# One TensorE operation for the logits of both heads of a query block

## What was changed

S1 is called once for the two heads of a query block, at hh = 0. Each piece is one TensorE operation that writes `lg[0]` for head 0 and `lg[1]` for head 1, with the matmuls of the two heads in alternation, and names all four halves of the two buffers as written. Two sigmoids follow, one for each head. The count that chose a buffer for each piece now moves with the projections alone.

```diff
@@ S1 @@
-                    sl_ = cnt["piece"] % NLB
-                    cnt["piece"] += 1
...
-                    lk = [("ps", "lg%da" % sl_), ("ps", "lg%db" % sl_)]
-
-                    def fqk(e, sl_=sl_, hs=hs, col0=col0, cb=cb, c0=c0, m=m, p_=p_):
+
+                    def fqk(e, col0=col0, cb=cb, c0=c0, m=m, p_=p_):
                         ins = None
+                        hsl = [slice(0, 64), slice(64, 128)]
+                        if p_ == 0:
+                            for hh in range(2):
+                                e.matmul(out=lg[hh][:, 0:128], lhsT=qT[cb][hsl[hh], col0:col0 + 128],
+                                         rhs=kT[cb][hsl[hh], c0:c0 + 128], start=True, stop=False)
+                            for hh in range(2):
+                                ins = e.matmul(out=lg[hh][:, 0:128], lhsT=identb[:, :], rhs=negmask[:, :], start=False, stop=True)
                         for sub in range((m + 511) // 512):
                             mm = min(512, m - sub * 512)
-                            lo_ = 0
-                            if p_ == 0 and sub == 0:
-                                e.matmul(out=lg[sl_][:, 0:128], lhsT=qT[cb][hs, col0:col0 + 128],
-                                         rhs=kT[cb][hs, c0:c0 + 128], start=True, stop=False)
-                                ins = e.matmul(out=lg[sl_][:, 0:128], lhsT=identb[:, :], rhs=negmask[:, :], start=False, stop=True)
-                                lo_ = 128
+                            lo_ = 128 if (p_ == 0 and sub == 0) else 0
                             if mm > lo_:
-                                ins = e.matmul(out=lg[sl_][:, sub * 512 + lo_: sub * 512 + mm], lhsT=qT[cb][hs, col0:col0 + 128],
-                                               rhs=kT[cb][hs, c0 + sub * 512 + lo_: c0 + sub * 512 + mm], start=True, stop=True)
+                                for hh in range(2):
+                                    ins = e.matmul(out=lg[hh][:, sub * 512 + lo_: sub * 512 + mm], lhsT=qT[cb][hsl[hh], col0:col0 + 128],
+                                                   rhs=kT[cb][hsl[hh], c0 + sub * 512 + lo_: c0 + sub * 512 + mm], start=True, stop=True)
                         return ins
...
+                    lk = [("ps", "lg0a"), ("ps", "lg0b"), ("ps", "lg1a"), ("ps", "lg1b")]
                     P.op("pe", fqk, reads=[("q", cb, qb // 4), "maskd", "identb"] + kk, writes=lk)
-                    P.op("act", lambda e, sl_=sl_, p_=p_, ib=ib, m=m: e.activation(
-                        out=PiX[ib][:, 1 + p_ * 1024: 1 + p_ * 1024 + m], in_=lg[sl_][:, 0:m], func=AF.Sigmoid, scale=-0.125),
-                        reads=lk, writes=[("pix", ib, p_)])
+                    for hh in range(2):
+                        ib = (n + hh) % NPIX
+                        P.op("act", lambda e, hh=hh, p_=p_, ib=ib, m=m: e.activation(
+                            out=PiX[ib][:, 1 + p_ * 1024: 1 + p_ * 1024 + m], in_=lg[hh][:, 0:m], func=AF.Sigmoid, scale=-0.125),
+                            reads=[("ps", "lg%da" % hh), ("ps", "lg%db" % hh)], writes=[("pix", ib, p_)])
@@ the loop over n @@
-                    S1(n)
+                    if hh == 0:
+                        S1(n)
```

More of the change, by code:

```diff
@@ L463, in S1 @@
             def S1(n):
-                c, qb, hh = items[n]
+                c, qb, _ = items[n]
                 cb = c % 2
@@ L467, in S1 @@
                 L = (NB - qb) * 128
-                ib = n % NPIX
-                hs = slice(hh * 64, (hh + 1) * 64)
                 npiece = (L + 1023) // 1024
                 for p_ in range(npiece):
-                    sl_ = cnt["piece"] % NLB
-                    cnt["piece"] += 1
                     c0 = col0 + p_ * 1024
                     m = min(1024, L - p_ * 1024)
-                    lk = [("ps", "lg%da" % sl_), ("ps", "lg%db" % sl_)]
-                    def fqk(e, sl_=sl_, hs=hs, col0=col0, cb=cb, c0=c0, m=m, p_=p_):
+                    def fqk(e, col0=col0, cb=cb, c0=c0, m=m, p_=p_):
```

## The program it belongs to

```python
SEQ, Q_BLOCK, SB_HEADS, SB_HEAD_DIM = 2048, 128, 16, 64

def _stick_breaking_attention(q, k, v):      # (B, S, H, Dh)
    ...
    for start in range(0, seq, Q_BLOCK):
        end = start + Q_BLOCK
        logits = jnp.einsum('bqhd,bkhd->bhqk', qf[:, start:end], kf[:, :end])
        ...
        mask = s_idx < t_idx
        log_not_beta = jnp.where(mask, jax.nn.log_sigmoid(-logits), 0.0)
        later = lax.cumsum(log_not_beta, axis=3, reverse=True) - log_not_beta
        weights = jnp.where(mask, jnp.exp(jax.nn.log_sigmoid(logits) + later), 0.0)
        outs.append(jnp.einsum('bhqk,bkhd->bqhd', weights, vf[:, :end]))
```

## Baseline

| | us |
|---|---|
| median of the 2 timed runs | 4134.92 |
| the timed runs | 4097.51 and 4172.34 |
| the profiled execution's own time | 3998.51 |
| its span, first to last instruction | 3996.9 |
| TensorE busy | 3243.5 (81%) |
| VectorE busy | 2166.2 (54%) |
| ScalarE busy | 1634.2 (41%) |
| GpSimd busy | 1625.7 (41%) |

### Profiler output for the unedited kernel

One profiled execution on the slowest core, in us unless ns is written; L12 is line 12 of the kernel. 1 busy time (PEld: TensorE's weight loads), 2 busy tenths in 40 slices (PEclk: granted clock), 3 DMA queues, 4 the chain that ended last, 5 costly groups with the idle time before them and its releaser, 6 DMA issues.

```text
span 3996.9 us, 63356 instructions; the slowest of 8 cores (3978.3 to 3996.9 us)
## 1 busy us (share of the span) xinstructions
PE 3243.5 (81%) x21184; PEld 1683.6 (42%) x21184; DVE 2166.2 (54%) x2017; ACT 1634.2 (41%) x2347; POOL 1625.7 (41%) x972
## 2 busy tenths in 40 slices
PE   2899998989898888785419999998989888887953
PEld 1645455545443333332116555554554333333421
DVE  6187787888411111734962777777783211117358
ACT  4166666667411111422332666666673111114123
POOL 4166666666410001542551666666563100015426
PEclk9998898998999999998759998988899999999977
DMA  3300000000331100244242000000003310002442
GB/s 96 38 9 9 7 9 9 9 4 1 30 33 13 11 0 0 22 40 113 84 119 30 10 9 9 9 7 9 4 2 35 32 11 8 1 0 22 40 124 90
DMA packets 203100, 111.17 MB, mean 28 GB/s; under 512 B 184836, under 2 KB 188932, under 8 KB 202790
## 3 DMA queue, kind: packets, MB, share of 16 engines
q0 software_dynamic: 187200, 50.34, 12.7%
q1 hardware_dynamic: 15590, 56.77, 4.3%
HBM read 140.65 MB, written 16.78 MB: 39 GB/s over the span
## 4 chain that ended last, share of the span: by engine, by line
PE 68%; DVE 12%; issue 10%; DMA 4%; ACT 4%; POOL 1%; DVEq 0%; ACTq 0%; SPq 0%; POOLq 0%
PE lg L307 12%; PE lg L435 9%; PE po L561 8%; PE pt L529 7%; PE lg L489 6%; PE lg L659 6%; PE po L659 5%; PE po L307 5%; PE lg L399 2%; PE lg L484 2%; PE lg L486 2%; DVE U L650 2%; DVE U L505 2%; DMA ws<-w_in 2%; ACT U L494 1%
## 5 line engine op out<-in xcount | busy, mean ns | idle before, releaser
L509 POOL TENSOR_TENSOR U<-U 128x1536 bf16<-128x1536 f32 (+15 forms) x512 | 1023.5, 1999 | 650.7 <-DVE U L505 498.9
L505 DVE TENSOR_TENSOR_SCAN U<-U,po 128x1536 f32<-128x1536 f32 (+15 forms) x512 | 1217.4, 2407 | 40.7 <-ACT U L494 38.0
L494 ACT ACTIVATE U<-lg 128x1024 f32<-128x1024 f32 (+7 forms) x768 | 570.9, 776 | 337.7 <-PE lg L489 291.5
L534 ACT ACTIVATE U<-pt 128x1024 bf16<-128x1024 bf16 (+7 forms) x768 | 568.2, 780 | 11.0 <-PE pt L529 9.7
L561 PE MATMUL po<-U,R 128*64 128x128 bf16 x4352 | 401.7, 230 | 85.8 <-DVE R L568 40.5
L435 PE MATMUL lg<-hT,ws 128*128 128x512 bf16 x1536 | 390.5, 403 | 19.1 <-DMA ws<-w_in 14.9
L489 PE MATMUL lg<-U 64*128 64x384 bf16 (+3 forms) x1248 | 346.7, 370 | 41.9 <-DVE U L445 28.7
L246 POOL DMA_DIRECT2D ws<-w_in x144 | 128.8, 899 | 602.2 <-PE lg L307 424.4
L307 PE MATMUL lg<-hT,ws 128*128 128x512 bf16 x1440 | 337.1, 385 | 32.4 <-DMA ws<-w_in 32.4
L529 PE MATMUL pt<-identb,U 128*128 128x128 bf16 x4352 | 358.3, 230 | 4.4 <-ACT U L534 3.3
L561 PEld LDWEIGHTS po<-U,R 128*64 128x64 bf16 x4352 | 282.3, 114 | 182.3 <-issue 140.4
(11 more groups left out here) (116 smaller groups left out, 3586.6 us busy)
## 6 DMA issues: line engine op xcount, KB each, us to landing
ws<-w_in POOLq DMA_DIRECT2D x144, 256.0 KB, 5.1
U<-x SPq DMA_DIRECT2D x64, 512.0 KB, 4.5
y<-R SPq DMA_DIRECT2D x32, 512.0 KB, 2.6
ws<-w_sb_proj POOLq DMA_DIRECT2D x16, 256.0 KB, 4.6
ws<-w_cv_proj POOLq DMA_DIRECT2D x16, 256.0 KB, 4.8
U<-w_out POOLq DMA_DIRECT2D x4, 1024.0 KB, 16.9
U<-ln_in_g SPq DMA_DIRECT2D x4, 512.0 KB, 4.8
U<-ln_in_b SPq DMA_DIRECT2D x4, 512.0 KB, 7.6
```

The costliest lines, as they stand in the source:

```text
L494: P.op("act", lambda e, sl_=sl_, p_=p_, ib=ib, m=m: e.activation(out=PiX[ib][:, 1 + p_ * 1024: 1 + p_ * 1024 + m], in_=lg[sl_][:, 0:m], fu ...
L505: P.op("dve", lambda e, ib=ib, L=L, zb=zb: e.tensor_tensor_scan(out=PiX[ib][:, 1:L + 1], data0=PiX[ib][:, 1:L + 1], data1=zb, initial=1.0, ...
L509: P.op("pool", lambda e, ib=ib, iw=iw, L=L: e.tensor_tensor(out=wb[iw][:, 0:L], in0=PiX[ib][:, 0:L], in1=PiX[ib][:, 1:L + 1], op=ALU.subtr ...
L534: P.op("act", lambda e, gw=gw, gp_=gp_, nbg=nbg: e.activation(out=wT[gw][:, 0:nbg * 128], in_=pt[gp_][:, 0:nbg * 128], func=AF.Copy), read ...
```

## Forecast, written ahead of the run

TensorE was taken as scarce in attention, VectorE close behind. Per chunk 18 + 14 - 10.8 = 21 us, less up to 10 absorbed, leaves about 11; 16 x 11 = 176 us, from 4,135 to about 4,310 us, range 4,140 to 4,460.

## Timing with the edit

Change in run time: +17.5%.

The changed kernel takes 4,700.75 us (median of 11 runs), the kernel before 4,000.84 us (median of 10): 1.1748 times as long, with a 95% interval of 1.1733 to 1.1763. The change costs 700 us.

What follows compares the result with a forecast made beforehand.

Steps and rivals of the forecast that it cites:

- the two waits: One PE operation claims both lg buffers, adding waits for sigmoids, 18 us a chunk, and projection evictions, 14 us a chunk.
- Two sigmoids, 18 us a chunk: In eight two-piece query blocks, the second piece waits for both heads' first-piece sigmoids, about 2.3 us each: 18 us a chunk.
- 14 us a chunk: In twelve blocks projecting the next chunk into lg, logits always wait for its eviction: 8 x 1.4 + 4 x 0.8.
- Half of the wide matmuls' time, 10.8 us a chunk: The two heads' 78 wide logits matmuls run side by side on TensorE, saving half of 21.6 us a chunk.
- The 10 us in which it idles anyway absorb up to 10 us of this.: TensorE's existing idle time absorbs up to 10 of 21 us a chunk, mostly in the widest blocks; about 11 left.
- The strongest way to the other side: Attention: matmuls overlap and queued scans hide most of both waits; half of 173 us shows, 4,050 us; faster over 2%: 0.15.

## Looking back

### Why the prediction was wrong

It said slower, 4,310 us in a range to 4,460; the kernel takes 4,701 us. The direction and the two waits were right, the size was four times too small: 176 us of loss against 700. (The forecast also started from 4,135 us, 134 above the 4,001 that the kernel before takes, so the two times look closer than the two losses are.)

**The main cause, as measured.** A logits operation that writes all of both PSUM buffers can start only when every reader of both is done, and what is issued behind it on TensorE, transposes and value products, waits with it. TensorE's idle time before logits matmuls rose from 70.5 to 585 us, and part of the work after such waits runs at half clock, another 260 us. Reordering the same instructions, with the second piece and the projection issued later so that other work stands beside sigmoids and evictions, brought the time from 4,701 to 4,145 us. The joint claim is only part of it: with both heads' logits merely issued one after the other, each still its own operation on one buffer, the kernel already took 4,374 us, 377 of the 700 us; the joint claim adds 326, net of the overlap.

**The sum, term by term.** Forecast: waits of 18 + 14 us a chunk, 512 us in all, less 173 of gain and up to 160 absorbed. Measured: the idle time before the logits grew by 514.5 us, the gain was 229 us, nothing was absorbed, other waits grew by 101 us, and work at the slower clock took 260 us more: 514.5 - 229 + 101 + 260 = 647 of the 700 us. The new waits were sized well; what was wrong is what they do to the rest.

**"Two sigmoids, 18 us a chunk" for the second piece.** Right in mechanism and size: 16 x 18 = 288 us forecast, 308 us measured, 266 more than the idle time before the same matmuls in the kernel before. With the second piece alone issued later the wait fell to 79 us and the time to 4,429 and 4,479 us.

**"14 us a chunk" for the projection's eviction.** Right in mechanism, 224 us forecast; the idle time before the first logits matmul went from 28.6 to 277.1 us, 249 more. That the two agree so well is in part luck: only 14 of the 16 chunks make a projection, and a wait for VectorE's eviction is 1.9 us on average (219.1 us in 114 waits), not 1.4. Its effect on the end was underrated: with the projection alone issued later the kernel took 4,261 and 4,297 us.

**"Half of the wide matmuls' time, 10.8 us a chunk" as the gain.** The overlap is real. The wide matmuls fell from 346.7 to 211.8 us, 135 instead of the forecast 173; in the kernel with matmuls put into the waits, at a mean clock of 0.907, they took 182.0 us, 165 less, so part of the shortfall is the clock. But the first matmul and the mask, which the sum left out, fell by 94.5 us too. The gain was 229 us, more than forecast.

**"The 10 us in which it idles anyway absorb up to 10 us of this."** This step failed. It allowed 32 - 10 = 22 us of idle time more in a chunk; the engine's idle time went from 10.0 to 50.6 us, 40.6 more. The old idle time stood before other instructions in the same queue and took up nothing of the new waits. The waits before transposes and value products even rose from 90 to 193 us; the timeline has such a wait, 1.50 us, for a copy that stands behind a pair of sigmoids in ScalarE's queue. VectorE's scans could hide the waits only if they bounded the stage, and they did not: in the changed kernel VectorE waited 882.7 us for value products, 230.5 before.

**The clock was not in the sum at all.** This is the largest missing term. The windows view of the changed kernel around two such waits (the stretch, its length, the busy time of PE, PEld, DVE, ACT and POOL, the granted clock, DMA's share and GB/s):

```profile
846.11:849.90 3.79, 2.81 (x17) 1.05 (x16) 3.43 (x1) 0.60 (x1) 3.19 (x2) 1.00 0.06 5
849.90:852.33 2.43, 0.03 (x3) 0.03 (x1) 0.00 (x0) 1.94 (x2) 2.43 (x1) 1.00 0.00 0
852.33:856.41 4.08, 3.93 (x35) 3.17 (x35) 0.00 (x0) 3.02 (x4) 0.65 (x1) 0.58 0.00 0
856.41:859.50 3.09, 2.94 (x37) 2.14 (x36) 2.91 (x2) 1.83 (x2) 0.00 (x0) 1.00 0.02 5
862.40:865.09 2.69, 0.01 (x3) 0.03 (x1) 1.52 (x1) 1.94 (x2) 2.14 (x2) 0.63 0.01 3
865.09:869.30 4.21, 4.06 (x31) 3.05 (x32) 0.00 (x0) 2.75 (x4) 2.06 (x1) 0.50 0.00 0
```

TensorE is busy 0.03 of 2.43 us, and in the next 4.08 us the granted clock averages 0.58 of 2.4 GHz, that is mostly the 1.2 GHz level; then it is back at 1.00, and in the next such wait it falls again. The timeline of the same kernel has the price in like work, 15 transposes in each row:

```profile
852.71 1.69 PE L530 MATMUL pt<-identb,U 128*128 128x128 bf16 x15
...
856.41 1.01 PE L530 MATMUL pt<-identb,U 128*128 128x128 bf16 x15
```

Not every wait is followed by this. The same view behind a wait of 2.40 us that ended at 230.27 us:

```profile
230.65 1.01 PE L530 MATMUL pt<-identb,U 128*128 128x128 bf16 x15
...
233.76 1.60 PE L530 MATMUL pt<-identb,U 128*128 128x128 bf16 x15
```

Here the first 15 transposes still run at the full rate and the next 15 do not. Over the kernel the transposes, value products and projections, unchanged in number, rose from 1,150.5 to 1,410.0 us. The page of the Trainium skill titled TensorE: Matmul & The Clock Gate, section What's actually happening, says that "the default state is throttled, and activity releases the throttle"; the trace agrees, with 0.58 and 0.50 in the work right behind the two waits shown, and 1.00 in the stretch from 856.41 us, with busy work ahead of it. With matmuls that nothing reads put into the waits, the mean granted clock rose from 0.816 to 0.907 and the time fell from 4,701 to 4,533 us. So the slower clock is worth at least 167 us at the end, since that gain is net of the added matmuls.

**The strongest way to the other side**, that finished scans queued ahead hide the waits, did not happen. The lead of four heads did hold for the scans, which waited only 12 us for sigmoids over the whole kernel. But the multiply behind the value products stands in the same queue of VectorE and waited 882.7 us for TensorE, so what TensorE lost was lost to the stage. What stays open: the 148 us by which even the reordered kernel is behind the kernel before. Its trace shows new waits of 169 us of the projection for sigmoids, and 169 us of the scans for the second piece; no run with both moves took those away.

### What to carry to other kernels

Before merging two operations, or only issuing them one after the other, list the buffers that they claim, and add each reader's time as a wait in the issuing engine's queue, in full, unless independent work is issued between; idle time that the engine had elsewhere paid for none of it here. On TensorE add a second term: much of what followed waits of some 2.5 us ran here at half clock, 1.69 us in place of 1.01 for 15 transposes, 260 us over the kernel. Running two half-height matmuls side by side saved 229 us of TensorE's work, but no order tried here turned that into a faster kernel: the best one took 4,145 us against 4,001.
